# Keys mix in plain fp32, row norms from squared transposed tokens, tiled weights and new homes and lists in a hybrid attention and expert block

### What is the reference?

```python
h = rmsnorm(concat(meta[16], x[512]))          # D = 1024, fp32
proj = h @ w_in                                # dq dk dv fq fk fv f_logit g_a g_b
# 4 differential heads (two softmax maps each, chunk mask, rope), value width 128
# 8 forgetting heads (width 64, causal, + c_t - c_s from cumsum(log_sigmoid(f)))
y_a = rmsnorm(P0 @ v - lam * (P1 @ v)) * 0.8
y_b = P @ v
mix = (sigmoid(g_a) * (y_a @ w_branch_diff) + sigmoid(g_b) * (y_b @ w_branch_fox)) @ w_out
h1 = hstream + mix;  h2 = rmsnorm(h1)
q = h2 @ w_q                                   # 8 heads x 2 x 128
s = q . subkeys                                # top 16 of 128 twice, then top 16 of 256 sums
y = sum_e softmax(best)_e * gelu(h2 . u[e]) * v[e]   # 8 x 16 experts a token, of 16384
out = (h1 + y)[16:]
```

### What does the change do?

- The mix of token rows and transposed probabilities is one plain fp32 matmul in place of three in fp32r. The rows are normalised in place by ScalarE; the low halves of rows and probabilities, made by VectorE, are gone. The meta rows stay as they were.
- The rows' norms come from squares of the transposed tokens (ScalarE), added over the eight blocks on VectorE and summed over partitions by four matmuls with a column of ones (`norms`); before, ScalarE squared the rows.
- Weights lie tiled in memory, so that each partition's part of a load is contiguous. The transposed tokens and the first weights load in 5 pieces each, not 8; the token rows load after the query weights.
- Several buffers live elsewhere, so that the gates' second chunk loads earlier, and the first half of the expert-query weights (`pq_chunk` 0 and 1) loads before the mix ends.
- The lists of TensorE, ScalarE and VectorE are reordered; TensorE's is shown in its new form. One of two instructions of the forget gate is merged into its neighbours.

```diff
-DQ, DK, DVO, FQ, FK, FV = (i * W for i in range(6))
+DQ, DK, DVO, FQ, FK, FV, GATES = range(7)
...
-GATES = FF + N_FOX
+PIECES = ((0, 1), (1, 2), (2, 4), (4, 6), (6, 8))
+PIECE_OF = [j for j, (a, b) in enumerate(PIECES) for _ in range(a, b)]
...
-        x_hi = over("x_hi", "ring", R2, [NT, D], F32R)
-        x_lo = [over(f"x_lo{i}", "V", i * D, [D], F32R) for i in range(NT)]
...
+        xsq = over("xsq", "ring", R3, [KD, SEQ])
...
-        w_gate = [[chunk[0], chunk[2]], [chunk[3], chunk[1]]]
+        late_chunk = over("late_chunk", "ring", R2, [KD, W])
+        w_gate = [[chunk[0], late_chunk], [chunk[2], chunk[3]]]
...
-        w_branch = [over(f"w_branch{i}", "chunks", (0, 2)[i] * KD * W, [4, D]) for i in range(2)]
-        out_chunk = [over(f"out_chunk{i}", "chunks", (3, 1)[i] * KD * W, [KD, W]) for i in range(2)]
+        w_branch = [over(f"w_branch{i}", "chunks", i * KD * W, [4, D]) for i in range(2)]
+        out_chunk = [late_chunk, chunk[2]]
         pq_chunk = [over(f"pq_chunk{i}", *place, [KD, W]) for i, place in enumerate(
-            (("ring", R2), ("V", 0), ("ring", R0), ("ring", R1)))]
-
-        ring_at = [("chunks", c * KD * W + i * 2 * D) for c in (0, 2, 3, 1) for i in range(2)] + \
-                  [("ring", r + i * 2 * D) for r in (R0, R1) for i in range(2)]
+            (("chunks", 3 * KD * W), ("kT", 0), ("ring", R0), ("ring", R1)))]
+
+        ring_at = [("chunks", c * KD * W + i * 2 * D) for c in range(3) for i in range(2)] + \
+                  [("ring", r + i * 2 * D) for r in (R2, R0, R1) for i in range(2)]
         ring = [over(f"ring{i}", *ring_at[i], [2 * D]) for i in range(RING)]
 
...
-        PT_hi = over("PT_hi", "ring", R3, [NT, BLOCKS, MIX_HEADS * BQ], F32R)
-        PT_lo = over("PT_lo", "kT", 0, [NT, BLOCKS, MIX_HEADS * BQ], F32R)
-        PTm = over("PTm", "kT", NT * BLOCKS * MIX_HEADS * BQ, [BLOCKS, MIX_HEADS * BQ], F32R)
+        PT = over("PT", "ring", R3, [NT, BLOCKS, MIX_HEADS * BQ])
+        hm = over("hm", "hm", 0, [KD, P], F32R)
+        PTm = over("PTm", "hm", 0, [BLOCKS, MIX_HEADS * BQ], F32R)
...
+                 ("kv", (0, 0)), ("norms", 0), ("kv", (0, 3)), ("headT", 0), ("logits", 0), ("kv", (0, 4)), ("headT", 1), ("kv", (1, 4)), ("rT", 0),
+                 ("headT", 2), ("kv", (1, 0)), ("headT", 3), ("q", 0), ("headT", 4), ("kv", (1, 1)), ("headT", 5), ("kv", (1, 2)), ("kv", (1, 3)),
+                 ("headT", 6), ("gate", (0, 0)), ("gate", (0, 1)), ("headT", 7), ("gate", (1, 0)), ("gate", (0, 2)), ("headT", 8), ("gate", (0, 3)),
+                 ("headT", 9), ("gate", (1, 1)), ("headT", 10), ("score", 0), ("score", 1), ("score", 2), ("score", 3), ("score", 4), ("PT", 0),
+                 ("score", 5), ("score", 6), ("PT", 1), ("score", 7), ("PT", 2), ("gate", (1, 2)), ("PTm", 0), ("PT", 3), ("PT", 4), ("gate", (1, 3)),
+                 ("PT", 5), ("keys_mix", 0), ("keys_mix", 1), ("keys_mix", 2), ("keys_mix", 3), ("keys_mix", 4), ("keys_mix", 5), ("keys_mix", 6),
                  ("keys_mix", 7), ("value_diff", 0), ("value_fox", 0), ("ydT", 0), ("value_fox", 1), ("branch", 0), ("branch", 1), ("merge", 0),
-                 ("out", 0), ("h2", 0), ("pq", 0), ("pqT", 0), ("keys", 0), ("pq", 1), ("pqT", 1), ("h2dup", 0), ("pq", 2), ("keys", 1), ("pqT", 2),
-                 ("pq", 3), ("keys", 2), ("pqT", 3), ("keys", 3)],
+                 ("out", 0), ("h2", 0), ("pq", 0), ("pqT", 0), ("keys", 0), ("pq", 1), ("h2dup", 0), ("pqT", 1), ("pq", 2), ("pqT", 2), ("pq", 3),
...
-            def load(dst, signals, w, c0, k_tiles=KD):
-                v = w.rearrange("(k p) n -> p k n", p=P)
+            def load(dst, signals, w, g, k_tiles=KD):
                 n = k_tiles // 2
                 for h in range(2):
-                    sp.dma_start(dst[:, h * n:(h + 1) * n, :], v[:, h * n:(h + 1) * n, c0:c0 + dst.shape[-1]]).then_inc(signals[h], 16)
-
-            w_kp = w_in.rearrange("(k p) n -> p k n", p=P)
-            for k in range(KD):
-                sp.dma_start(xT[:, k, :], x_t[:, k, :]).then_inc(xT_in[k], 16)
-                if k == 0:
+                    sp.dma_start(dst[:, h * n:(h + 1) * n, :], w[g, :, h * n:(h + 1) * n, :]).then_inc(signals[h], 16)
+
+            for j, (a, b) in enumerate(PIECES):
+                sp.dma_start(xT[:, a:b, :], x_t[:, a:b, :]).then_inc(xT_in[j], 16)
+                if j == 0:
                     sp.dma_start(small[:, :], small_c).then_inc(small_in, 16)
-                sp.dma_start(chunk[0][:, k, :], w_kp[:, k, DK:DK + W]).then_inc(first_in[k], 16)
-            for i in range(NT):
-                sp.dma_start(xin[i], x[i * P:(i + 1) * P, :]).then_inc(x_in[i], 16)
+                sp.dma_start(chunk[0][:, a:b, :], w_in[DK, :, a:b, :]).then_inc(first_in[j], 16)
             sp.dma_start(hTo[:, :, :], own_t).then_inc(own_in, 16)
-            sp.dma_start(wf[:, :, :], w_kp[:, :, FF:FF + N_FOX]).then_inc(own_in, 16)
+            sp.dma_start(wf[:, :, :], w_ff).then_inc(own_in, 16)
             for dst, src in ((ident[:, :], ident_c), (ropeC[:, :, :], rope_c), (ropeS[:, :, :], rope_s), (gain[:, :, :], gains)):
                 sp.dma_start(dst, src).then_inc(const_in, 16)
+            load(chunk[1], landed["FK"], w_in, FK)
             sp.dma_start(xin[META_R][0:STACK, :], meta).then_inc(x_in[META_R], 16)
-            load(chunk[1], landed["FK"], w_in, FK)
-            for h in range(2):
-                sp.dma_start(xin[OWN_R][h * OWN:(h + 1) * OWN, :], x_own).then_inc(x_in[OWN_R], 16)
             for dst, src in ((mask_stage, masks), (lam_stage, lam_rows), (dec_heads[:, :], dec_sel)):
                 sp.dma_start(dst, src).then_inc(late_in, 16)
             load(w_q[0], landed["Q"], w_in, DQ)
             load(w_q[1], landed["Q"], w_in, FQ)
+            for h in range(2):
+                sp.dma_start(xin[OWN_R][h * OWN:(h + 1) * OWN, :], x_own).then_inc(x_in[OWN_R], 16)
+            for i in range(NT):
+                sp.dma_start(xin[i], x[i * P:(i + 1) * P, :]).then_inc(x_in[i], 16)
             sp.wait_ge(s["kv_item"], ITEMS)
             load(w_gate[0][0], landed["GA"], w_in, GATES)
+            load(w_gate[0][1], landed["GA"], w_in, GATES + 1)
             sp.wait_ge(s["q_done"], 1)
-            load(w_gate[0][1], landed["GA"], w_in, GATES + W)
-            load(w_gate[1][0], landed["GB"], w_in, GATES + 2 * W)
+            load(w_gate[1][0], landed["GB"], w_in, GATES + 2)
+            load(w_gate[1][1], landed["GB"], w_in, GATES + 3)
             sp.wait_ge(s["kv_item"], 2 * ITEMS)
-            load(w_gate[1][1], landed["GB"], w_in, GATES + 3 * W)
             sp.dma_start(bias, b_gate).then_inc(bias_in, 16)
             load(w_value[0], landed["DV"], w_in, DVO)
             load(w_value[1], landed["FV"], w_in, FV)
+            load(w_branch[1], [branch_in[1]] * 2, w_bf, 0, 4)
             sp.wait_ge(s["gate_mm"], 1)
             load(w_branch[0], [branch_in[0]] * 2, w_bd, 0, 4)
-            load(w_branch[1], [branch_in[1]] * 2, w_bf, 0, 4)
+            load(out_chunk[0], landed["O"], w_out, 0)
             sp.wait_ge(s["gate_mm"], 2)
-            load(out_chunk[0], landed["O"], w_out, 0)
-            load(out_chunk[1], landed["O"], w_out, W)
+            load(out_chunk[1], landed["O"], w_out, 1)
+            load(pq_chunk[0], landed["PQ0"], w_pq, 0)
+            sp.wait_ge(s["scores_ready"], 2 * NT)
+            load(pq_chunk[1], landed["PQ0"], w_pq, 1)
             sp.wait_ge(s["ph_late"], KD)
-            load(pq_chunk[0], landed["PQ0"], w_pq, 0)
-            load(pq_chunk[1], landed["PQ0"], w_pq, W)
+            sp.wait_ge(s["yf_psum"], 1)
+            sp.dma_start(hs, x_res).then_inc(post_in, 16)
             sp.dma_start(dup, dup_c[:, 0:2 * P].rearrange("p (h q) -> p h q", h=2)).then_inc(post_in, 16)
             sp.dma_start(stack, dup_c[:, 2 * P:2 * P + OWN]).then_inc(post_in, 16)
-            sp.dma_start(hs, x_res).then_inc(post_in, 16)
             sp.dma_start(gffn, gain_ffn).then_inc(post_in, 16)
             sp.dma_start(subk, subkeys_t).then_inc(subk_in, 16)
-            sp.wait_ge(s["yf_psum"], 1)
-            load(pq_chunk[2], landed["PQ1"], w_pq, 2 * W)
-            load(pq_chunk[3], landed["PQ1"], w_pq, 3 * W)
+            load(pq_chunk[2], landed["PQ1"], w_pq, 2)
+            load(pq_chunk[3], landed["PQ1"], w_pq, 3)
...
+            def norms(_):
+
+                pe.wait_ge(squares_added, KD - 1)
+                for t in range(NT):
+                    ins = mm(PS[:, 5 * W + t:5 * W + t + 1], xsq[:, 0, t * P:(t + 1) * P], ones[:, 0:1], start=True, stop=True)
+                ins.then_inc(norm_mm, 1)
+
...
-                    pe.wait_ge(s["PT_high"], len(MIXED))
-                    pe.wait_ge(s["PT_low"], len(MIXED))
+                    pe.wait_ge(s["PT_copied"], len(MIXED))
...
-                    for n, (rows, mixed) in enumerate(((x_hi[:, i, fs], PT_hi), (x_hi[:, i, fs], PT_lo), (x_lo[i][:, fs], PT_hi))):
-                        begin = (i, n) == (0, 0)
```

(131 more changed lines are left out.)

55 lines of the change are left out of this document (28 added, 27 removed).

### Where does the old version spend its time?

The page is one execution under the profiler, slowest core; times in us unless marked ns, Lnnn a source line. Parts: engine busy times, 40 slices in busy tenths (PEclk is TensorE's granted clock), DMA queues, the critical chain, the costliest instruction groups (busy, mean ns, idle before and its releaser), DMA issues.

```text
span 396.2 us, 3981 instructions; the slowest of 8 cores (388.4 to 396.2 us)
## 1 busy us (share of the span) xinstructions
PE 289.2 (73%) x1356; PEld 144.7 (37%) x1356; DVE 236.9 (60%) x600; ACT 107.7 (27%) x242; POOL 79.7 (20%) x85
## 2 busy tenths in 40 slices
PE   5978899999997998898735546463656666666565
PEld 5757765773657997334410001010100011000000
DVE  2445896978793221216488988878655554555443
ACT  3662557845662241101221031103000000000000
POOL 2000100000000000003632338732543243332000
PEclk9889899999998999999985869965855555555556
DMA  7999991578999907995799999999999999999992
GB/s 169 306 294 282 331 309 47 170 255 244 300 326 341 320 8 237 315 318 205 258 304 336 342 346 337 347 343 339 344 309 342 338 344 342 344 329 343 334 343 99
DMA packets 32922, 114.34 MB, mean 289 GB/s; under 512 B 3621, under 2 KB 4645, under 8 KB 24709
## 3 DMA queue, kind: packets, MB, share of 16 engines
q0 software_dynamic: 9360, 67.11, 49.8%
q1 hardware_dynamic: 23541, 46.96, 37.7%
HBM read 113.80 MB, written 0.26 MB: 288 GB/s over the span
## 4 chain that ended last, share of the span: by engine, by line
DMA 32%; PE 30%; DVE 22%; ACT 6%; issue 5%; SPq 2%; POOL 1%; DVEq 0%
DMA ring<-uv,idx 30%; PE PS L477 10%; PE PS L589 4%; PE PS L726 4%; DVE dot_junk L1313 3%; DMA chunk<-w_in 2%; PE PS L588 2%; SPq L367 2%; PE PS L529 2%; POOL ring L1376 1%; DVE chunk_lo L1016 1%; DVE ss L1054 1%; PE PS L618 1%; PE PS L606 1%; PE PS L434 1%
## 5 line engine op out<-in xcount | busy, mean ns | idle before, releaser
L726 PE MATMUL PS<-ring,diag 128*64 128x512 f32 x256 | 109.9, 967 | 80.8 <-DVE diag L1302 80.8
L1376 POOL DMA_INDIRECT ring<-uv,idx x63 | 72.6, 1153 | 236.0 <-DVE idx L1239 140.8
L1313 DVE CUSTOM_DVE_ANT_0 dot_junk<-ring,h2dup 128x1024 f32<-128x1024 f32 x64 | 78.2, 1222 | 43.3 <-DMA ring<-uv,idx 43.2
L726 PEld LDWEIGHTS PS<-ring,diag 128*64 128x64 f32 x256 | 17.8, 190 | 171.8 <-DVE diag L1302 160.9
L947 ACT ACTIVATE act<-dots 128x1 f32<-128x1 f32 x64 | 13.0, 203 | 159.9 <-DVE dots L1313 159.9
L1302 DVE TENSOR_SCALAR diag<-stack,act,gate 128x64 f32<-128x64 f32 x64 | 26.7, 417 | 16.4 <-ACT act L947 16.3
L434 PE MATMUL PS<-w_hi,h_hi 128*128 128x512 f32 x64 | 26.6, 415 | 6.4 <-DVE chunk_lo L1012 6.4
L435 PE MATMUL PS<-w_hi,h_lo 128*128 128x512 f32 x64 | 26.3, 411 | 0.0
L436 PE MATMUL PS<-chunk_lo,h_hi 128*128 128x512 f32 x64 | 26.3, 411 | 0.0
L477 PE MATMUL PS<-chunk,hTo 128*64 128x512 f32 x96 | 22.4, 601 | 0.3 <-DVE heads L1063 0.3
L1171 DVE TENSOR_SCALAR mix_fox<-PS,small 128x256 f32<-128x256 f32 x8 | 3.9, 485 | 21.7 <-PE PS L591 21.7
(11 more groups left out here) (244 smaller groups left out, 427.3 us busy)
## 6 DMA issues: line engine op xcount, KB each, us to landing
chunk<-w_in SPq DMA_DIRECT2D x14, 1024.0 KB, 13.0
pq_chunk<-w_pq SPq DMA_DIRECT2D x8, 1024.0 KB, 15.8
w_value<-w_in SPq DMA_DIRECT2D x4, 1024.0 KB, 18.0
out_chunk<-w_out SPq DMA_DIRECT2D x4, 1024.0 KB, 17.8
xT<-x_t SPq DMA_DIRECT2D x8, 256.0 KB, 7.5
chunk<-w_in SPq DMA_DIRECT2D x8, 256.0 KB, 7.8
xin<-x SPq DMA_DIRECT2D x4, 512.0 KB, 10.9
w_branch<-w_bd SPq DMA_DIRECT2D x2, 1024.0 KB, 17.8
```

The costliest lines, as they stand in the source:

```text
L726: ins = mm(PS[h * OWN:(h + 1) * OWN, 5 * W:6 * W], diag[:, j % 4, :], ring[j % RING][:, D + h * W:D + (h + 1) * W], start=(j == 0), stop=( ...
L1313: nc.vector.tensor_tensor_reduce(out=dot_junk, in0=ring[j % RING][:, 0:D], in1=h2dup, scale=1.0, scalar=0.0, op0=ALU.mult, op1=ALU.add, ac ...
L1376: nc.gpsimd.indirect_dma_start(ring[j % RING], None, uv, bass.IndirectOffsetOnAxis(ap=idx[:, j:j + 1], axis=0)).then_inc(gathered[j % RING ...
```

### How long did it take before?

| | |
|---|---|
| median of 3 runs | 400.74 us (400.66 to 416.79) |
| the profiled execution's own time | 398.0 us |
| its span, slowest core | 396.2 us (cores 388.4 to 396.2) |
| TensorE, VectorE, ScalarE, GpSimd busy | 289.2, 236.9, 107.7, 79.7 us |
| DMA | 114.34 MB, mean 289 GB/s |
| of it gathers | 67.11 MB |

### What did the forecast say?

The prediction took the gathers to set the end, and a chain through TensorE, nearly the bound until the mix, to set when they start. Its terms, -6 + 4 - 1 = -3 us, gave 397.5 us, range 391.5 to 403.5 us.

### Did it help?

Faster: a run takes 0.6% less time than it did.

The changed kernel takes 397.26 us (median; 396.13 to 398.45) where the kernel before takes 400.66 us beside it: a ratio of 0.994, 95% interval 0.9919 to 0.9962. Faster by 0.6%, within 2%, and 0.24 us from the 397.5 us forecast. In some executions a group of cores was granted a lower clock than the others; they are left out of every comparison of times.

What follows compares the result with a forecast made beforehand.

Steps and rivals of the forecast that it cites:

- The end is set by the gathers: Last 171 us: DMA engines 95% busy at 326 GB/s, all gathered bytes stay, so earlier first expert indices count.
- The mix starts about 6 us earlier: Before the mix: 2.4 + 2.5 us of TensorE's waits and 1 us of small waits return.
- 2.4 us for the last low half of the probabilities: Just ahead of the mix: TensorE's 2.4 us wait for the last low half, made by VectorE, returns.
- 2.5 us from fewer and more contiguous first loads: At the front: 2.5 of TensorE's 6.4 us wait for the first split weights return, as loads land sooner.
- the way to the other side: Coarser first pieces and added squares delay the first keys, the gain before the mix vanishes, its full 5 us stay: about 405 us.
- 1 us in small waits: Between the first split weights and the last low half: TensorE's small waits return 1 us.
- I take 4: In the mix: plain fp32 makes it 5 us longer, 3 if fewer weight loads need hiding; 4 us taken.
- The estimate of 3.8 us an item: In the mix: 1920 fp32 columns at 1.81 ns, 3.5 us, plus 0.3 for meta rows, against about 3.1 us before.
- The query weights that load ahead end no wait of TensorE: Expert-query weights loaded ahead: they end no TensorE wait that the prediction could see, so no gain was counted.
- The 1 us at the gathers behind the eighth: Moving the duplicated tokens ahead may return the 1.1 us spent on them, starting the gathers behind the eighth sooner.
- the sum of -3 us: Whole kernel: -6 for the earlier mix start, +4 for the longer mix, -1 at the gathers; about 397.5 us.

### Why was the prediction right, and where its steps were not?

**The main cause.** On the average core the change moves almost nothing before the gathers: the mix starts 1.2 us sooner and lasts 3.1 us longer (29.3 us from first to last start against 26.2), and a stall of 2.0 us in the mean, in the value products behind it, is gone, so that the first gather starts at 182.2 us instead of 182.5, in the mean of eight cores. What makes the kernel 0.6% to 0.9% faster is above all that the slowest core is closer to the others: over all executions it falls from 398.0 to 395.0 us, where the mean falls from 393.5 to 392.3 us, and the two cores of a pair end 2.5 us apart instead of 5.4. Much of that evenness seems to go with the stall, which struck each core differently: the value products took between 4.5 and 7.9 us before, and 4.2 or 4.3 on every core after. In the profiled execution the two cores of a pair were 1.7 us apart in the length of these products alone, of 3.7 us at the first gather; in two traces of the changed kernel they are 1.6 and 1.3 us apart at the first gather. With the mix alone changed the stall is gone and a pair ends 3.3 us apart instead of 5.6, but the time isn't measurably better (ratio 0.9973, interval up to 1.0035). A warning goes with this: with the stall removed in another way, by holding loads back, the pair stayed 5.5 us apart, as the cores then waited unevenly, up to 4.7 us, for rows that landed late. Which part of the change lowers the mean by 1.2 us, and which brings the rest of the evenness, stays open: tiled weights alone widen the pair to 7.7 us, so it isn't they by themselves; the first loads in five pieces, the order of the loads and the engines' lists were not tried alone.

**The bound was right.** "The end is set by the gathers": the stretch from 225 us on runs at 324 GB/s, as the 326 of before, and the last expert sum starts 206.7 us after the first gather, against 205.7, in the mean of the cores. What counts is when the first indices are known.

**"The mix starts about 6 us earlier" failed.** It was 1.2 us (0.5 in a second trace). Its three terms:
- 2.4 us for the last low half of the probabilities: 1.7 us came back, but not from there. From the last transpose to the mix it took 2.66 us in the mean and takes 0.95. With the low halves removed and the lists kept it still took 2.59: ScalarE was busy for 2 us with the probabilities of the meta rows before it copied the last transposed ones. The wait's name was that of the last signal, and the work ahead of that signal set its length. By the trace it is the new order of the lists that moved this work away; that order was not tried alone.
- 2.5 us from fewer and more contiguous first loads: nothing. The squares of the first keys start at 31.2 us against 30.7, and traces with the same front scatter more than that (31.0 to 32.2 in three with the change, 30.6 to 32.9 in three without). With the squares, sums and norm matmuls left out they start at 29.4 us. So the loads may have given 1.3 us, and the new norms, which stand ahead of the first keys, took about 1.9. The prediction had put the added squares into the way to the other side only, not into the sum.
- 1 us in small waits: nothing that shows. The freed VectorE matters little, since TensorE is busy 39.7 of 40 us before the scores: taking 9.2 us from VectorE alone started the mix 0.7 us sooner.

**"I take 4" for the longer mix was right in mechanism, slightly high.** At full clock an item took 3.11 us before (core 3: eight items' last matmuls start from 122.8 to 144.6 us) and takes 3.59 now (core 0: 122.6 to 147.7), so eight cost 3.8 us more. The estimate of 3.8 us an item from the scores' 1.81 ns a column was too high by 0.2. The mean rose by only 3.1 us because before, seven of eight cores ran the first items at a lowered clock. The prediction missed that: it read the mix of the profiled core as eight items of 3.1 us, 24.8 in all, but there it began at 121.4 us and took 26.5. Windows of core 0 and of core 3 of the kernel before, the first us of the mix (clock after POOL):

```profile
122.00:126.00 4.00, 4.00 (x18) 4.00 (x17) 0.00 (x0) 0.00 (x0) 0.00 (x0) 0.57 1.03 374
```

```profile
122.00:126.00 4.00, 4.00 (x28) 4.00 (x27) 0.74 (x2) 0.73 (x2) 0.00 (x0) 1.00 0.95 334
```

Core 0 is granted 0.57, near the lower of the two levels (1.2 of 2.4 GHz), and its mix lasts 26.5 us; core 3 has 1.00 and 24.8 us. Both had waited 2.4 us just before the mix, so the wait alone doesn't decide it. The changed kernel has a smaller dip on cores 4 to 7 (0.81 to 0.86 between 126 and 134 us), where the mix takes 1.3 us longer than on the others. The Trainium skill (FP8 and Floating Point Precision, TensorE Precision Notes) says that true FP32 takes 4 passes through the array; the trace agrees, since 3.59 us less 0.37 for the meta rows (an estimate: 768 columns at the 0.48 ns that a column of the old item took, 3.11 us for 6528) is 1.68 ns for each of 1920 columns, 4.0 cycles at 2.4 GHz.

**"The query weights that load ahead end no wait of TensorE" was right.** With that load put back behind the mix, the value products still took 4.2 us, and no wait for the weights shows up to the first gather, on the four cores at full clock.

**The 1 us at the gathers behind the eighth was real but didn't reach the end.** In the mean of the cores the ninth gather starts 15.3 us after the first instead of 16.2, but the thirteenth, which waits for a free ring slot, 31.3 us after it instead of 29.5, since the first sum of fetched rows starts 1.7 us later: three of the four steps of key scores now stand right ahead of the sums in TensorE's list, and the last of them starts at 207.2 us instead of 199.8.

**What the sum left out.** A program fetch. TensorE stood still for up to 3.4 us in the middle of the value products, at the same matmul on seven of eight cores, and went on 1.3 to 1.5 us after a block of instructions had come through DMA queues full of weights. It needs both: with the mix shortened it is gone though the loads stay (the products take 4.3 us), and with the loads moved away it is gone though the mix stays (4.2 us). In the waits of before it stood as a wait for "issue", and the prediction didn't ask what it was. So the sum of -3 us met the measured 3.4 us by luck: the gain before the mix was 5 us too high, and a stall of 2 us and the evenness of the cores were missing from it.

### What carries over to other kernels?

A matmul scheme with fewer instructions but more cycles costs what the columns say, here 0.48 us more for an item of 3.11; price it by that. Before crediting a wait to the step whose signal came last, look at what the engine ahead of it was doing: here the step was removed and the wait stayed. Before crediting work taken from one engine, look at whether another is full in the same stretch. An idle gap for "issue" in an unrolled loop, with an instruction packet shortly before its end and full queues around it, was a fetch here: both the loads and the length of the code ahead moved it. And when the metric is the slowest of eight cores, read the spans of all of them over several executions: here the mean moved by 1.2 us, the slowest by 3.0.

### What did the runs show of the hardware?

- A 0.02 MB block of instructions on the instruction queue held TensorE for 1.1 to 3.4 us on seven cores while weights were loading (275 GB/s on core 2 from 149 to 156 us), and for nothing on the eighth, where it came earliest. With 2 GB/s on the queues at the same place there was no stop. The Trainium skill (Runtime: NRT & Kernel Launch, Instruction fetch mechanics) says that the sequencer refills in blocks of 16 KiB and that crossing one is mostly hidden. The traces agree on the block and on most crossings; this one wasn't hidden.
- The two cores of a pair share unevenly when both load at once: 294 against 226 GB/s from 3 to 24 us with tiled weights in eight pieces, and 7.6 us between their first keys. The Trainium skill (HBM Reference, Specifications (TRN2)) has the two cores of a domain on one memory, at about 358 GB/s each; the 520 GB/s of the two together stay below that, so a full memory alone isn't shown to be the reason, and the reason stays open.
